# One list of pieces in place of slots for the attention stage of a hybrid encoder block

### What is the reference?

```python
def gla_branch(q, k, v, og, a_lr, ...):             # chunks of 64 tokens, 4 heads, dk 128, dv 256
    log_a = log_sigmoid(a_lr @ w_alpha_up + b_alpha_up) / 16
    b = cumsum(log_a within a chunk); mid = b[32]; b_last = b[63]
    a_fwd = (q * exp(b - mid)) @ (k * exp(mid - b)).T        # used where s <= t
    a_rev = (q * exp(mid - b)) @ (k * exp(b - mid)).T        # used where s > t
    o_intra = where(lower, a_fwd, a_rev) @ v
    u_c = (k * exp(b_last - b)).T @ v                        # per chunk
    state = exp(b_last) * state + u_c                        # scan over chunks
    o_inter = (q * exp(b)) @ (state before the chunk)
    o = rmsnorm(o_intra + o_inter) * head_gain * silu(og)
    return o @ w_out

def short_conv_branch(u_x, u_b, u_c, conv_w, w_out):
    u = u_c * u_x
    return (u_b * causal_dwconv3(u)) @ w_out

# reference: h = rms_norm(x); q, k, v, og, u_x, u_b, u_c, gates = split(h @ w_in)
# merge of both branches, then SwiGLU, then the per-layer embedding, each with a sandwich norm
```

### What was edited?

The slots and their two registers go. `near` is cut in two: `near` issues the four small products of a unit, `state` the VectorE work behind them (mask, state copies, state updates). `og_block` is cut in two as well: the product with its three ScalarE passes, and `og_rest`, which multiplies and releases the dense bank. The convolution becomes three functions, for its x, c and b blocks. One list of words then emits everything: a letter for the piece, a number for its step and unit; the first four half-blocks of the convolution stand in the list, the others in a loop behind it.

```diff
-            def late():
-                tt(sg, bk[:, :], sg, ALU.mult, [bb, SOb[i]], [SOb[i]])
...
-            ahead(slot["n"] + 1, late)
+            self.gb[i] = (bk, bb)
+
+        def og_rest(self, i):
+            bk, bb = self.gb[i]
+            sg = SO_r[i].ap
+            tt(sg, bk[:, :], sg, ALU.mult, [bb, SOb[i]], [SOb[i]])
+            for hh in range(2):
+                o = sg[:, hh * 256:(hh + 1) * 256]
+                P.emit("pool", lambda e, o=o: e.tensor_tensor(out=o, in0=o, in1=hgb, op=ALU.mult), reads=[cb], writes=[SOb[i]])
 
         def near(self, hh, i):
...
             for hf, (bu, bbu, o) in enumerate(us):
                 mm(bu[:, o:o + 256], bbu, [(kd_r[self.j][hf].ap[:, i, hh * 128:(hh + 1) * 128], v_r[self.j].ap[:, i, hh * 256:(hh + 1) * 256])],
                    [kdb[self.j][hh], vb[self.j][i]], first=(hf == 1))
+            self.nb[(hh, i)] = us
+
+        def state(self, hh, i):
+
+            h = self.pair * 2 + hh
+            a_, t_ = i % 2, self.unit(hh, i) % 3
+            us = self.nb[(hh, i)]
+            bk, bb, _ = us[0]
             tt(atm_r[a_].ap, bk[:, 0:256].rearrange("p (a b) -> p a b", a=2), mfr, ALU.mult, [bb, cb], [atmb[a_]])
             for hf in range(2):
...
-    then, first_of = {}, {}
-    slot = {"n": 0}
...
+    def conv_x(cc, half):
+        if cc >= len(conv_w):
+            load(cc + 2)
+        wx, _, _, wb, ts, hb = conv_of(cc, half)
+        bk, bb = dense.next()
+        mm(bk[:, :], bb, [(wx[:, k, :], hT[:, k, ts]) for k in range(16)], [wb, hb])
+        act(cv["ux"][half].ap, bk[:, :], AF.Copy, [bb], [cv["uxb"][half]])
...
+    DO2 = {"q": step_of(Step.q_block, 2), "k": step_of(Step.k_block, 2), "v": step_of(Step.v_block, 4), "o": step_of(Step.og_block, 4),
+           "l": step_of(Step.og_rest, 4), "K": step_of(Step.k_flip, 2), "t": step_of(Step.out_flip, 4),
+           "N": step_of(lambda p, u: p.near(u // 4, u % 4), 8), "M": step_of(lambda p, u: p.state(u // 4, u % 4), 8),
+           "F": step_of(lambda p, u: p.far(u // 4, u % 4), 8), "g": step_of(lambda p, u: p.gated(u // 4, u % 4), 8),
+           "d": lambda n: (lambda: decays[n // 4].one(little), decays[n // 4].two, decays[n // 4].three, decays[n // 4].four)[n % 4](),
+           "s": lambda n: seed(n), "w": load, "Z": conv_room, "X": lambda n: conv_x(n // 2, n % 2), "C": lambda n: conv_c(n // 2, n % 2), "B": lambda n: conv_b(n // 2, n % 2)}
+    ORDER2 = """q0 k0 v0 d4 d5 d6 q1 k1 d7 K0 v2 d8 v1 d9 K1 d10 N0 q2 v6 N1 M0 M1 o0 l0 F0 d11 k2 N2 v3 d12 g0 M2 K2 o1 N3 N4
+        o2 d13 M3 F1 M4 l2 F2 o3 N5 l1 M5 d14 F3 g1 g2 l3 q3 d15 k3 d16 v5 N6 F4 v4 M6 g3 d17 F5 g4 d18 N7 K3 g5 M7 v7
+        N8 M8 q4 F6 g6 d19 F7 k4 g7 t1 d20 w0 t0 t2 d21 o4 F8 l4 d22 q5 t3 o5 g8 N9 M9 l5 o6 N10 M10 o7 N11 M11 N12 F9
+        l6 v9 l7 g9 F10 M12 k5 K4 F11 g10 d23 N13 M13 g11 v10 d24 d25 d26 q6 w1 N14 M14 F12 v8 g12 d27 k6 N15 o8 F13 l8
+        t4 g13 v11 F14 s1 M15 g14 d28 N16 M16 K5 v12 N17 M17 N18 F15 M18 o9 F16 o10 t5 t6 l9 d29 g15 g16 F17 v14 l10 N19
+        M19 t7 F18 d30 g17 o11 g18 N20 F19 M20 q7 K6 F20 N21 l11 v15 g19 g20 o12 N22 M21 M22 t8 l12 v13 d31 N23 F21 g21
+        M23 k7 F22 g22 Z o13 N24 F23 o14 M24 N25 g23 M25 F24 K7 w2 o15 N26 l13 M26 X0 t10 g24 N27 l14 l15 C0 M27 t9 F25
+        B0 N28 M28 g25 F26 g26 X1 C1 N29 M29 F27 t11 F28 g27 B1 F29 g28 N30 g29 X2 M30 N31 M31 C2 F30 t12 B2 g30 F31 X3
+        t14 g31 C3 t15 B3 t13"""
+    for word in ORDER2.split():
+        DO2[word[0]](int(word[1:] or 0))
```

More of the change, by code:

```diff
@@ L732, in __init__ @@
             self.sb = {}
-            self.ob = {}
+            self.ob, self.nb, self.gb = {}, {}, {}
             self.ts = slice(self.half * 512, (self.half + 1) * 512)
@@ L788, in og_block @@
             act(sg, sg, AF.Exp, [SOb[i]], [SOb[i]], scale=-1.0)
-            def late():
-                tt(sg, bk[:, :], sg, ALU.mult, [bb, SOb[i]], [SOb[i]])
-                for hh in range(2):
-                    o = sg[:, hh * 256:(hh + 1) * 256]
-                    P.emit("pool", lambda e, o=o: e.tensor_tensor(out=o, in0=o, in1=hgb, op=ALU.mult), reads=[cb], writes=[SOb[i]])
-            ahead(slot["n"] + 1, late)
+            self.gb[i] = (bk, bb)
[6 more added lines that the diff above has]
+                P.emit("pool", lambda e, o=o: e.tensor_tensor(out=o, in0=o, in1=hgb, op=ALU.mult), reads=[cb], writes=[SOb[i]])
         def near(self, hh, i):
@@ L804, in near @@
             ts = slice(i * 128, (i + 1) * 128)
-            a_, t_ = i % 2, self.unit(hh, i) % 3
             bk, bb = little.next()
@@ L876, in build_program @@
-    steps = [Step(n) for n in range(4)]
[L878 to L906, removed]
@@ L907, in build_program, with load @@
+    steps = [Step(n) for n in range(4)]
+    conv_w = []
+    def load(n):
+        if n == 0:
             load_v(1)
-        if n == 2:
+        elif n == 1:
             load_o(1)
[L910 to L933, removed]
+        else:
+            conv_w.append(wload(w_conv[n - 2]))
@@ new lines, in step_of, with go, conv_room @@
+    def step_of(f, per):
+        def go(n):
+            stp = steps[n // per]
+            stp.wv, stp.wo = wv_of.get(stp.pair), wo_of.get(stp.pair)
+            f(stp, n % per)
+        return go
+    cv = {}
+    def conv_room(n):
+        M.drop(wk_r, wal_r, wq_r, GT_r[1], aug_r)
+        r = M.take_at(B0 + 5632, 16384, BF16, "p (k t) -> p k t", k=8)
+        cv["ua"], cv["uab"] = r, r.buf("ua")
+        for name, size in (("ux", 2048), ("u", 514 * 4), ("y", 2048)):
+            rs = [M.take(size, F32) for _ in range(2)]
+            cv[name], cv[name + "b"] = rs, [r.buf(f"{name}{j}") for j, r in enumerate(rs)]
+        cv["hal"] = M.take(64, F32)
+        cv["halb"] = cv["hal"].buf("hal")
@@ L934, in build_program, with conv_of @@
+    def conv_of(cc, half):
         flat, wb = conv_w[cc]
         wx, wbb, wc = [k3(flat[:, j * 2048:(j + 1) * 2048], 16) for j in range(3)]
[L936 to L967, removed]
@@ L968, in build_program, with conv_c @@
-    assert not then and not first_of, (then, first_of)
+        return wx, wbb, wc, wb, slice(half * 512, (half + 1) * 512), hTb[half * 4:half * 4 + 4]
+    def conv_x(cc, half):
[5 more added lines that the diff above has]
+        act(cv["ux"][half].ap, bk[:, :], AF.Copy, [bb], [cv["uxb"][half]])
+    def conv_c(cc, half):
+        wx, _, wc, wb, ts, hb = conv_of(cc, half)
+        u, ub = cv["u"][half].ap, cv["ub"][half]
+        if half == 0:
+            hal, halb = cv["hal"].ap, cv["halb"]
+            bkh, bbh = little.next()
+            mm(bkh[:, 0:2], bbh, [(wx[:, k, :], hTh[:, k, :]) for k in range(16)], [wb, hThb])
+            mm(bkh[:, 2:4], bbh, [(wc[:, k, :], hTh[:, k, :]) for k in range(16)], [wb, hThb], first=False)
+            act(hal[:, 0:2], bkh[:, 0:2], AF.Copy, [bbh], [halb])
+            tt(u[:, 0:2], bkh[:, 2:4], hal[:, 0:2], ALU.mult, [bbh, halb], [ub])
+        else:
+            P.emit("dve", lambda e, o=cv["u"][0].ap: e.tensor_copy(out=u[:, 0:2], in_=o[:, 512:514]), reads=[cv["ub"][0]], writes=[ub])
+        bk, bb = dense.next()
+        mm(bk[:, :], bb, [(wc[:, k, :], hT[:, k, ts]) for k in range(16)], [wb, hb])
+        tt(u[:, 2:514], bk[:, :], cv["ux"][half].ap, ALU.mult, [bb, cv["uxb"][half]], partw=[ub])
@@ new lines, in conv_b @@
+    def conv_b(cc, half):
+        _, wbb, _, wb, ts, hb = conv_of(cc, half)
+        u, ub, y, yb = cv["u"][half].ap, cv["ub"][half], cv["y"][half].ap, cv["yb"][half]
+        bk, bb = dense.next()
+        mm(bk[:, :], bb, [(wbb[:, k, :], hT[:, k, ts]) for k in range(16)], [wb, hb])
+        P.emit("dve", lambda e: e.tensor_scalar(out=y, in0=u[:, 0:512], scalar1=convw[:, cc, 0:1], scalar2=None, op0=ALU.mult),
+               reads=[ub, cb], writes=[yb])
+        for j in (1, 2):
+            stt(y, u[:, j:j + 512], convw[:, cc, j:j + 1], y, ALU.mult, ALU.add, [ub, cb, yb], [yb])
+        tt(cv["ua"].ap[:, cc, ts], bk[:, :], y, ALU.mult, [bb, yb], partw=[cv["uab"]])
@@ L969, in build_program @@
+    for word in ORDER2.split():
+        DO2[word[0]](int(word[1:] or 0))
+    for n in range(4, 16):
+        conv_x(n // 2, n % 2)
+        conv_c(n // 2, n % 2)
+        conv_b(n // 2, n % 2)
     M.drop(gla_r, S_r, *kd_r[0], *v_r, *SO_r, *[r for rs in QK_r for r in rs], *E_r, *kT_r, *sbf_r, *ubt_r, *atm_r, *atT_r, jk_r, *dec_r)
-    M.drop(*ux_r, *u_r, *y_r, hal_r)
+    ua_r, ua, uab = cv["ua"], cv["ua"].ap, cv["uab"]
+    M.drop(*cv["ux"], *cv["u"], *cv["y"], cv["hal"])
     mix_r = M.take_at(B0 + 90112, 32768, BF16, "p (k t) -> p k t", k=16)
```

### Where does the old version spend its time?

The page is one execution under the profiler, slowest core; times in us unless marked ns, Lnnn a source line. Parts: engine busy times, 40 slices in busy tenths (PEclk is TensorE's granted clock), DMA queues, the critical chain, the costliest instruction groups (busy, mean ns, idle before and its releaser), DMA issues.

```text
span 2081.3 us, 25824 instructions; the slowest of 8 cores (2064.5 to 2081.3 us)
## 1 busy us (share of the span) xinstructions
PE 1991.4 (96%) x10064; PEld 942.1 (45%) x10064; DVE 582.5 (28%) x911; ACT 477.6 (23%) x990; POOL 155.4 (7%) x185
## 2 busy tenths in 40 slices
PE   4999999999999999999799999999999999998896
PEld 3644455444444444444344444444444444444342
DVE  4836665433211111216310111110110011006416
ACT  4744553100111111116300000100000011014655
POOL 0011111000000000000000000000000000000233
PEclk9999999999999999999999999999999999999998
DMA  9830314554454543858564444434443454375353
GB/s 245 197 57 1 58 24 62 92 79 74 70 82 72 81 73 49 162 81 219 142 110 74 74 85 90 92 69 80 81 78 62 81 89 73 72 149 125 73 92 162
DMA packets 49796, 194.21 MB, mean 93 GB/s; under 512 B 3307, under 2 KB 4715, under 8 KB 43660
## 3 DMA queue, kind: packets, MB, share of 16 engines
q0 software_dynamic: 38688, 137.44, 40.0%
q1 hardware_dynamic: 10988, 55.13, 8.2%
HBM read 313.20 MB, written 16.78 MB: 159 GB/s over the span
## 4 chain that ended last, share of the span: by engine, by line
PE 89%; DMA 5%; DVE 3%; issue 2%; ACT 1%; DVEq 0%; POOL 0%; SPq 0%; ACTq 0%; POOLq 0%
PE bank L368 88%; ACT arena L356 1%; DMA arena<-w_ffu 1%; DMA arena<-w_k 1%; PE bank L376 1%; DVE arena L362 1%; DVE arena L359 1%; DMA arena<-w_ple 1%; DMA arena<-w_mix 1%; DMA arena<-xp 0%; DVE arena L407 0%; DVE arena L526 0%; DVE arena L818 0%; DVEq L158 0%; DVE arena L1065 0%
## 5 line engine op out<-in xcount | busy, mean ns | idle before, releaser
L368 PE MATMUL bank<-arena 128*128 128x512 bf16 (+3 forms) x9408 | 1957.9, 369 | 50.4 <-DVE arena L359 11.2
L368 PEld LDWEIGHTS bank<-arena 128*128 128x128 bf16 (+1 forms) x9408 | 899.9, 98 | 1084.2 <-issue 84.5
L359 DVE TENSOR_TENSOR arena<-bank,arena 128x512 f32<-128x512 f32 (+4 forms) x432 | 312.7, 738 | 1380.2 <-PE bank L368 1150.7
L356 ACT ACTIVATE arena<-bank 128x512 f32<-128x512 f32 (+8 forms) x408 | 227.0, 563 | 1482.6 <-PE bank L368 1089.0
L356 ACT ACTIVATE arena<-arena 128x1 f32<-128x1 f32 (+4 forms) x393 | 215.3, 563 | 68.3 <-DMA arena<-xp 18.0
L362 DVE SCALAR_TENSOR_TENSOR arena<-arena 128x512 f32<-128x512 f32 (+3 forms) x73 | 88.8, 1221 | 7.2 <-ACT arena L356 2.2
L344 POOL DMA_DIRECT2D arena<-w_ffu x44 | 31.4, 713 | 610.4 <-PE bank L368 428.9
L376 PE MATMUL bank<-arena 128*128 128x128 bf16 x656 | 51.0, 228 | 21.5 <-DVE arena L407 16.9
L376 PEld LDWEIGHTS bank<-arena 128*128 128x128 bf16 x656 | 44.4, 102 | 36.4 <-issue 26.3
L1364 POOL TENSOR_TENSOR arena<-arena 128x512 f32<-128x512 f32 x31 | 46.1, 1489 | 92.9 <-DVE arena L359 46.1
L362 DVE SCALAR_TENSOR_TENSOR arena<-bank,arena 128x256 bf16<-128x256 f32 (+1 forms) x64 | 33.2, 518 | 51.2 <-ACT arena L356 26.0
(11 more groups left out here) (30 smaller groups left out, 80.0 us busy)
## 6 DMA issues: line engine op xcount, KB each, us to landing
arena<-w_ffu POOLq DMA_DIRECT2D x44, 1024.0 KB, 8.5
arena<-w_gate POOLq DMA_DIRECT2D x16, 1536.0 KB, 13.7
arena<-w_fd POOLq DMA_DIRECT2D x16, 1408.0 KB, 11.1
arena<-x SPq DMA_DIRECT2D x16, 1024.0 KB, 9.7
arena<-w_conv POOLq DMA_DIRECT2D x8, 1536.0 KB, 13.7
arena<-xp SPq DMA_DIRECT2D x8, 1024.0 KB, 12.8
arena<-w_mix POOLq DMA_DIRECT2D x4, 2048.0 KB, 17.2
x1s<-arena SPq DMA_DIRECT2D x8, 1024.0 KB, 12.5
```

The lines of the kernel that those rows point to most:

```text
L356: P.emit("act", lambda e: e.activation(out=out, in_=in_, func=func, **kw), reads=reads, writes=writes, partw=partw)
L359: P.emit("dve", lambda e: e.tensor_tensor(out=out, in0=in0, in1=in1, op=op), reads=reads, writes=writes, partw=partw)
L368: P.emit("pe", lambda e, l=l, r=r, j=j: e.matmul(out_ap, lhsT=l, rhs=r, start=(start and j == 0), stop=(stop and j == n - 1)), reads=reads ...
```

### How fast was the old version?

| | |
|---|---|
| time, median of 3 runs | 2082.74 us (2081.79 to 2295.69) |
| the profiled execution's own time | 2082.87 us |
| its span on the slowest core (core 6) | 2081.3 us; the eight cores 2064.5 to 2081.3 us |
| mean granted TensorE clock of the cores | 0.989 to 0.993 |
| TensorE matmul busy | 1991.4 us, 96% |
| VectorE busy | 582.5 us, 28% |
| ScalarE busy | 477.6 us, 23% |
| GpSimd busy | 155.4 us, 7% |

### Did it help?

New time over old: 0.9951, so close to no change.

The changed kernel takes 2072.35 us (median of 5 runs) against 2082.74 us before; the ratio is 0.9951 with a 95% interval of 0.9931 to 0.997, so it is faster by 0.3% to 0.7%. A few runs of either kernel, above 2100 us, were disturbed and stand outside this ratio.

A forecast was written before the change was run, and what follows sets the result against it. The prediction took TensorE to bound the stretch, with only 9.1 us of attention-stage idle time to win, two thirds of it won: 2082.7 - 6.5 = 2076 us, range 2069 to 2085 us.

The forecast's parts named there:

- The bound: Whole stretch the change acts on: TensorE busy 1991.4 of 2081.3 us, so only its attention-stage idle time, 9.1 us, is winnable.
- a state or a small bank: Attention stage: eleven TensorE waits on VectorE, together 9.1 us, were for either; earlier scores and separate state updates can shorten them.
- the third: Attention stage: VectorE loaded up to 17.6 of 20 us, so some waits stay; two thirds won, 6 to 7 us.
- The other side: Attention stage: a far part or dense block waits on VectorE in half of 32 units, 16 us, giving 2090 us.
- The weights: Weight transfers shouldn't come in between: second convolution weight lands in 13.7 us, with six dense blocks, 21.7 us, before its use.

### Why was the prediction right, and what it mis-sized?

The prediction was 2076 us in a range of 2069 to 2085; measured were 2072.35 us, so the direction, the stage and the range held.

**The cause of the measured gain.** VectorE runs its pieces in the order of issue. In the kernel before, the gated product (a unit's output times its norm and its gate), which gives the output's bank back, came too late in that order for the product that takes the bank next: TensorE waited 9.1 us, eleven times, until it was done. At eight of the waits, 6.9 us, the gated product stood behind other VectorE work; the one that ended the longest, 1.33 us, had its input at 207.86 us and began at 211.58, behind a state update, a scan and two decay products. At three, 2.2 us, it had itself stood up to 0.85 us for ScalarE. The old order left little room: counted from the order of issue, 24 of the 32 units had their bank taken again after one dense block of 3.6 us. In the list that holds for 6 of the 32, the others have two dense blocks or more between; and it sets VectorE's pieces apart, so that no stretch of 20 us has more than 14.7 us of its work, in place of 17.6. TensorE's waits on VectorE are gone, and the stage, from the first seed product to the last load of a merge weight, is 10.9 us shorter on every core, 650.7 us in place of 661.6, which accounts for the 10.4 us of the medians. How much of it is the longer way round to a bank and how much the spread of VectorE's work, no run separates.

It takes the order and the cut together. With scores and state updates cut apart but left in the old slots the kernel took 2082.5 us, ratio 0.9998 (0.9986 to 1.0011). With the new order but the state update put back directly behind its scores it took 2083.3 us in one run, and the stage 663.8 to 665.7 us. With the gated products alone put back to early places the stage lost 4.4 of the 10.9 us again, in one run whose own time of 2071.8 us doesn't show it.

**What wasn't the cause.** In the kernel before, gated products stood 26.0 us for ScalarE at the front of VectorE's queue, and 4.5 us in the changed one. That looks like the cause, but all save 1.9 us of it lay where TensorE waited for nothing, and behind the long stands VectorE had caught up and stood for TensorE again before TensorE's next wait. With the cut alone in the old slots these stands grew to 39.0 us and TensorE's waits fell to 6.3 to 7.1 us; with the state updates back at the scores they were 3.0 us and TensorE waited 10.4.

**The bound.** That TensorE's dense products bound the stretch, so that only its idle time could be won, was right: 90% of the chain is dense products after the change too, and the idle time is what went.

**What the waits were for.** The prediction left open whether it was a state or a small bank, and counted on scores issued earlier and state updates apart to shorten them. It was the bank: with six small banks and two dense ones in the old order, the 8.7 us of idle time at the 256-wide products fell to 0.0. But waits of 8.7 us turned up elsewhere, most at dense blocks, and the time was 0.9988 (0.9972 to 1.0004) of the time before. And the cut by itself did little: in the old slots TensorE still waited 6.3 to 7.1 of the 9.1 us.

**The step that was mis-sized.** The prediction took VectorE's load, up to 17.6 of 20 us, as a reason for a third of the 9.1 us to stay, and put the gain at 6.5 us. All of it went, and the stage gained 10.9; the third stood without a working. A load of 17.6 us in one stretch wasn't lack of VectorE time: the neighbouring stretches had 4.7 to 12.9 us, so it was a matter of order, which is what the change sets. No stretch of 20 us has more than 14.7 us now, and VectorE stands 39.7 us in the stage for products that TensorE hasn't made yet.

**The 1.8 us over the idle time.** The stage won 10.9 us where only 9.1 were idle. The rest stands in busy time: on core 6 from 150 to 480 us the 192 products of 256 columns are busy for 31.8 us before and 28.9 us after. With six small banks in the old order, where no wait stood at those products, they took 30.2 us; in the list with the state updates back at the scores, where the waits stood at dense blocks, 29.1. So about half of the difference goes with the waits at these products and the rest with the order they are issued in; why an order makes them shorter, no run shows.

**The other side.** The strongest way to a slower kernel was put as far parts and dense blocks that wait on VectorE, 16 us and 2090 us. In the changed kernel nothing of it happened, but the list turns into it when it is disturbed: with scores issued only directly ahead of their state updates TensorE waited 12.0 us and the kernel took 2087.16 us, and with the state updates directly behind the scores the waits stood at dense blocks, up to 3.0 us each.

**The weights.** They didn't come in between, as predicted: no wait on a transfer stands in the stage. The margin is in the order of GpSimd's queue: with each gate's late product put directly ahead of the next dense block, the first convolution weight was issued at 336.05 us in place of 320.52, behind a multiply of GpSimd, and TensorE waited 5.9 to 8.3 us for it.

What stays open, besides the share of the longer way round to a bank: how much the cut of the gate block is worth by itself, since the run that undid it moved that weight load too; and whether a list of uncut pieces in an order of its own would come near, which wasn't tried.

### What carries over to other kernels?

When TensorE waits for an engine that is busy only a part of the time, look at what that engine did directly ahead of each wait: whether it stood for a third engine, or worked on pieces that could have come later. Sums mislead here, of its load as of its own waits: of 26.0 us of stands in the kernel before all but 1.9 us cost nothing, and a load of 17.6 in 20 us was a matter of order. Then count what lies between the piece that frees a buffer and the piece that takes it again. Cut pieces at the point where another engine's result comes in, and issue the second part where the result is there; the cut without the new place gave nothing here, and neither did this list with the cut undone. Issuing orders of this kind are fragile: one class of pieces moved back cost the stage between 4.4 and 17.6 us, as waits at other banks or at a weight whose load stands behind a multiply, and as a lower clock of TensorE.

### What did the runs show of the hardware that was not expected?

The granted clock of TensorE fell in stretches with waits, and not on all cores that had the same waits. With the cut in the old slots, these are the table's rows by stretch on core 0 (the third number from the end is the granted clock):

```profile
200.00:220.00 20.00, 18.28 (x92) 8.79 (x91) 16.38 (x40) 7.46 (x21) 1.45 (x2) 0.91 0.00 0
...
260.00:280.00 20.00, 20.00 (x110) 10.28 (x109) 12.39 (x30) 10.63 (x28) 0.00 (x0) 0.91 0.64 99
```

and on core 3 of the same execution:

```profile
200.00:220.00 20.00, 17.86 (x99) 8.78 (x97) 17.06 (x42) 8.88 (x26) 1.47 (x3) 1.00 0.00 0
...
260.00:280.00 20.00, 19.57 (x121) 10.92 (x120) 12.65 (x31) 11.44 (x31) 0.00 (x0) 1.00 0.62 96
```

Both cores had waits of at most 0.9 us, 6.3 and 7.1 us in all, yet core 0 took 661.5 us for the stretch to the last merge weight and core 3 took 659.4. A mean of 0.91 is time at 1.2 GHz mixed with time at 2.4 GHz. With the wait of 8.3 us for a weight the granted clock of that stretch, 340 to 360 us, was 0.74. In the kernel before, with waits up to 1.3 us, and in the changed one it was 1.00 in every stretch of the stage. With six small banks, whose waits were up to 1.9 us, it stayed at 1.00 on all eight cores as well, so the longest wait doesn't tell. In the two runs that undid one side of the cut (state updates back at their scores, scores back at their state updates) it fell on every core in some stretch, to 0.83 to 0.93, and the stage lost 13.1 to 17.6 us where the waits were some 10.4 and 12.0 us. So a wait in this stage can cost more than its row, and on some cores only. The Trainium skill, "TensorE: Matmul & The Clock Gate", section "HAM oscillation — how this bites in real kernels", says that waits for transfers between bursts of matmuls throttle the clock to half rate; the run with the 8.3 us wait for a weight agrees, with 0.74. The falls beside waits of 0.9 us aren't the case that the section describes.
